# A 4 MB state copy between two DRAM tensors, issued in the prompt's attention instead of in the new tokens' attention

**Trace summary.** The page is one execution under the profiler, slowest core; times in us unless marked ns, Lnnn a source line. Parts: engine busy times, 40 slices in busy tenths (PEclk is TensorE's granted clock), DMA queues, the critical chain, the costliest instruction groups (busy, mean ns, idle before and its releaser), DMA issues. The chain is left out here.

```text
span 2564.4 us, 44988 instructions
## 1 busy us (share of the span) xinstructions
PE 2274.3 (89%) x13982; PEld 1856.0 (72%) x13982; DVE 1213.3 (47%) x1851; ACT 798.7 (31%) x1362; POOL 712.9 (28%) x780
## 2 busy tenths in 40 slices
PE   8999994798886768899899889697999999999998
PEld 2444442698883457677766677486999999999998
DVE  1778775233333246566566666663111111145554
ACT  2122221233330035545455555322111111133332
POOL 1998985565523512122122211000000000000000
PEclk9999997599998879878789999898999999999999
DMA  7688886644448463555265523322111111122200
GB/s 261 204 263 266 253 260 207 148 123 115 113 99 245 89 168 105 145 139 138 80 165 145 136 92 99 110 81 91 46 49 45 45 49 45 46 74 75 73 32 26
DMA packets 322185, 317.03 MB, mean 124 GB/s; under 512 B 132354, under 2 KB 230060, under 8 KB 321668
## 3 DMA queue, kind: packets, MB, share of 16 engines
q1 hardware_dynamic: 255124, 240.17, 31.6%
q0 software_dynamic: 18448, 46.72, 7.5%
q10 hardware_dynamic: 48432, 27.93, 3.9%
HBM read 283.00 MB, written 36.44 MB: 125 GB/s over the span
## 5 line engine op out<-in xcount | busy, mean ns | idle before, releaser
L234 POOL TENSOR_TENSOR key_products<-key_pages,sb_q_rows 128x512 f32<-128x512 f32 x256 | 341.0, 1373 | 83.4 <-DMA key_pages<-in_cache_sb_kv 54.9
L382 PE MATMUL pp<-w_in_sb,xT_sb 128*128 128x512 f32 (+3 forms) x864 | 357.8, 575 | 6.3 <-DMA w_in_sb<-in_w_in 6.3
L2084 PE MATMUL pg<-h_turned_hi,w_gu_hi 128*128 128x344 f32 x1056 | 338.2, 320 | 9.9 <-DVE h_turned_lo L2132 9.9
L2086 PE MATMUL pg<-h_turned_hi,w_gu_lo 128*128 128x344 f32 x1056 | 338.1, 320 | 0.0
L2085 PE MATMUL pg<-h_turned_lo,w_gu_hi 128*128 128x344 f32 x1056 | 337.9, 320 | 0.0
L382 PEld LDWEIGHTS pp<-w_in_sb,xT_sb 128*128 128x128 f32 (+1 forms) x864 | 157.5, 184 | 197.4 <-issue 190.2
L2195 POOL DMA_DIRECT2D out_y_prompt<-y_rows x32 | 17.5, 546 | 905.3 <-DVE y_rows L2253 905.3
L1012 POOL TENSOR_SCALAR late<-late 128x128 f32<-128x128 f32 (+3 forms) x64 | 105.3, 1645 | 525.5 <-DVE late L1259 525.4
L2127 DVE TENSOR_TENSOR w_gu_lo<-late,w_gu_hi 128x512 fp32r<-128x512 f32 x88 | 60.9, 692 | 401.9 <-ACT w_gu_hi L2097 401.9
L2213 PE MATMUL py<-w_down_hi,act_hi 128*128 128x256 f32 x704 | 202.6, 288 | 16.6 <-DVE w_down_lo L2270 16.6
L2084 PEld LDWEIGHTS pg<-h_turned_hi,w_gu_hi 128*128 128x128 f32 x1056 | 199.4, 189 | 10.3 <-issue 9.7
(11 more groups left out here) (297 smaller groups left out, 4757.2 us busy)
## 6 DMA issues: line engine op xcount, KB each, us to landing
key_pages<-in_cache_sb_kv SPq DMA_DIRECT2D x256, 256.0 KB, 3.1
late<-in_cache_sb_kv SPq DMA_DIRECT2D x256, 256.0 KB, 3.0
late<-in_w_gate_up SPq DMA_DIRECT2D x88, 256.0 KB, 2.9
late<-in_cache_nsa_kv POOLq DMA_DIRECT2D x256, 64.0 KB, 2.6
late<-in_cache_nsa_kv SPq DMA_DIRECT2D x256, 64.0 KB, 2.5
late<-in_w_down SPq DMA_DIRECT2D x4, 2816.0 KB, 11.1
w_in_sb<-in_w_in SPq DMA_DIRECT2D x5, 2048.0 KB, 17.3
scratch_T_hi<-turned_hi ACTq DMA_DIRECT2D x8, 896.0 KB
```

The lines of the kernel that those rows point to most:

```text
L234: eng.tensor_tensor(prod[:, m % PR], kr[:, m % KR], qb[:, b % 2], ALU.mult).then_inc(multiplied, 1)
L382: mm = eng.matmul(pp[0:R, m % 4, 0:b - a], xT[:, u, k, 0:R], w[:, k, a:b], start=(k == 0), stop=(k == KT - 1))
L2084: eng.matmul(pg[:, e, c, 0:CW], w_hi[:, h, j, :], hT_hi[:, k, cols], start=k == 0, stop=False)
L2086: mm = eng.matmul(pg[:, e, c, 0:CW], w_lo[:, h, j, :], hT_hi[:, k, cols], start=False, stop=k == KT - 1)
```

**Old kernel.**

| what | us |
|---|---|
| median of three runs | 2556.6 (2553.5 to 2563.56) |
| profiled execution: its time | 2565.99 |
| profiled execution: its span | 2564.4 |
| PE busy in the span | 2274.3 (89%) |
| DVE busy | 1213.3 (47%) |
| ACT busy | 798.7 (31%) |
| POOL busy | 712.9 (28%) |
| the copy of the state is issued at | 792.6 |
| the small copy behind it is issued at | 793.2 |

**Task.**

```python
def layer_step(xp, xs, c_nsa, c_sb, s_win, page_table, ...):
    ...
    q_s, gates_s, nsa_s, win_s, q_sb_s, sb_s = project(rms_norm(xs, g_attn), pos_s, w_in, g_q, g_k)
    ...
    o_cmp_s, o_slc_s = nsa_context(q_s, pos_s, nsa_all, *cmp_w)
    wb = s_win.shape[1]
    win_all = jnp.concatenate([s_win, win_s], axis=1)
    ...
    return (yp, ys, nsa_p, nsa_s, sb_p, sb_s, win_keep_p, win_all[:, dseq:])
```

**Modification.** The two DMAs that write the window state leave GpSimd's stream in `attend_new` and are issued by GpSimd at step 42 of the first body of `attend_prompt` (step 10 of the second head), between two of the loads of the next head. SyncE waits for them at the end of `attend_prompt` instead of at the end of `attend_new`.

```diff
@@ attend_prompt
+        vx_loaded, dec_loaded, ones_set, pool_steps, state_stored = map(sem, (..., "state_stored"))
...
                 store_row(NH - 1)
                 eng.wait_ge(row_stored, 16 * (NH + 1))
+                eng.wait_ge(state_stored, 32)
...
                             load_head(h + 1, 1 - s // H, slice(i, i + 1))
+                        if zero(N) and s == 42:
+                            eng.dma_start(io["win_s_out"][:, 0:WINDOW - 1, :], io["state"][:, 1:WINDOW, :]).then_inc(state_stored, 16)
+                            eng.dma_start(io["win_s_out"][:, WINDOW - 1, :], io["win_new"]).then_inc(state_stored, 16)
@@ attend_new, SyncE
                 eng.wait_ge(o_stored, 64)
-                eng.wait_ge(outs_stored, 32)
@@ attend_new, GpSimd
                 for b in range(0, NB, 2):
                     forced(eng, b)
-                eng.dma_start(io["win_s_out"][:, 0:WINDOW - 1, :], io["state"][:, 1:WINDOW, :]).then_inc(outs_stored, 16)
-                eng.dma_start(io["win_s_out"][:, WINDOW - 1, :], io["win_new"]).then_inc(outs_stored, 16)
                 eng.wait_ge(ids_set, 1)
                 gather(eng, 1, range(NB))
```

More of the change, by code:

```diff
@@ L896, in attend_prompt @@
         orow = sb("o_row", [1, 512])
-        vx_loaded, dec_loaded, ones_set, pool_steps = map(sem, ("vx_loaded", "dec_consts_loaded", "ones_set", "pool_steps"))
+        vx_loaded, dec_loaded, ones_set, pool_steps, state_stored = map(sem, ("vx_loaded", "dec_consts_loaded", "ones_set", "pool_steps", "state_stored"))
         sb_loaded = [sem("sb_head_loaded0"), sem("sb_head_loaded1")]
@@ L1402, in attend_new @@
                  "rows_done", "oh_done", "ids_done", "ids_set", "k_turned", "k_saved", "new_turned", "new_saved", "win_scored", "win_max", "win_exped",
-                 "win_turned", "win_saved", "sel_scored", "sel_max", "sel_exped", "sel_turned", "sel_saved", "o_done", "o_read", "o_ready", "o_stored", "outs_stored")
+                 "win_turned", "win_saved", "sel_scored", "sel_max", "sel_exped", "sel_turned", "sel_saved", "o_done", "o_read", "o_ready", "o_stored")
         (q_spread, pt_set, cmp_scored, cmp_max, cmp_exped, cmp_probs, cmp_turned, cmp_saved, outer_done, base_done,
          rows_done, oh_done, ids_done, ids_set, k_turned, k_saved, new_turned, new_saved, win_scored, win_max, win_exped,
-         win_turned, win_saved, sel_scored, sel_max, sel_exped, sel_turned, sel_saved, o_done, o_read, o_ready, o_stored, outs_stored) = map(sem, names)
+         win_turned, win_saved, sel_scored, sel_max, sel_exped, sel_turned, sel_saved, o_done, o_read, o_ready, o_stored) = map(sem, names)
         GATHERS = [(j, z) for z in range(NG) for j in range(KVH)]
```

**Estimate beforehand.** The prediction took the DMA engines to bound the new tokens' attention for a while, then GpSimd's gather issue to limit the gain. Its sum was 2556.6 - 5.2 + 2 = 2553.4 us, range 2545 to 2562.

**After the run.** New time over old: 1.0069, so slower.

The kernel with the change takes 2574.64 us (median of 4 runs, 2568.41 to 2579.86) against 2555.05 us before (median of 4): the ratio is 1.0069 with a 95% interval of 1.0037 to 1.0102. It is slower by 9 to 26 us (0.37 to 1.02%), and the forecast was 2553.4 us with a range up to 2562; a loss of over 0.5% had been given a chance of 0.09.

What follows compares the result with a forecast made beforehand.

Steps and rivals of the forecast that it cites:

- at most 5.2 of the 12.4 us: New tokens' attention: most of TensorE's 12.4 us wait goes, at most 5.2 us kept, the rest returning as later sequences' waits.
- The bound that was named: New tokens' attention: GpSimd issues 80 gathers, 0.92 us each, until 884.29, so the last keys land not much before 887.4.
- an estimate of 2.5 us: New tokens' attention: about 2.5 us charged in the last keys' landing after GpSimd's last gather, estimated from a 2.27 us wait.
- the ring: Prompt's attention: value pages were said to have some lead from it where the copy meets their stream; 2 us charged.
- the 2 us: Prompt's attention: the cost charged for the copy meeting the stream of value pages, on which TensorE waited only 4.0 us.
- the rejected alternative: Prompt's attention: copy's 24 us full DMA load starves value pages, wait grows 15 us, 2 us kept, 2570 us; chance 0.09.
- -5.2 and +2: Whole kernel: 5.2 us saved in the new tokens' attention, 2 us lost in the prompt's attention, taking 2556.6 to 2553.4 us.

**Why the prediction was wrong.**

The main cause: issued at step 42, the copy makes TensorE wait 21.0 us for value pages (the 256 KB loads, 128 rows of 2,048 bytes each, that SyncE streams for the new tokens' stick-breaking attention), where it waited 3.6 before, and this is more than the 5.6 us that the new tokens' attention gains. The copy of eight sequences goes out as 64 packets of 65,408 bytes, each busy for 2.41 us and eight in flight at a time, and a DMA engine that has one of them lets one 2,048-byte packet of the pages through per long packet (24 against 24 in 7.5 us). With a quarter of the copy left, in the same long packets, the wait was still 18.3 us and the time 2575.74 us; with 99% of the bytes in packets of 7,104 bytes the waits were 10.0 us; with the whole copy twenty steps later there was no such wait and the time was 2554.9 us; and without the copy the time was 2552.47 us, all beside 2557.96 us for the kernel before.

- **That the copy holds back the first gathers, and that its removal saves at most 5.2 of the 12.4 us that TensorE waits for the first selected keys: right, with two streams overlooked.** The stage of the new tokens went from 133.5 to 127.9 us. The 12.43 us at the first sequence are gone, and the waits at four later ones grew from 8.3 to 13.6 us. The bound that was named holds: GpSimd's 80 gathers still start when the ids are there and take 0.92 us each, and the last keys are now turned 1.7 us behind the last of them, where an estimate of 2.5 us had been charged. What the forecast did not say is that SyncE's and ScalarE's gathers were the late ones before, ending 5.6 to 5.8 us behind GpSimd's; without the copy they end ahead of it. The kernel without any copy has the same stage of 127.9 us, and in the three kernels with a changed copy it takes 128.2 to 129.5, so the gain is 4 to 5.6 us.
- **That meeting the value pages costs 2 us, since the ring gives them some lead: this is the step that failed.** The wait grew by 17.4 us (21.0 - 3.6), and the 2 us had not been worked out from any row. Two things were not read. One is the lead at that step: in the trace before, the second group of four pages was consumed at 1025.37 and the third at 1034.32, after a wait of 3.61 us, so the third had no lead left even without the copy. The forecast had read that TensorE waits for pages only 4.0 us in the 240 us around that place, which looked small as a total, but 3.6 of it stood at this very group, which is wanted four steps behind the place where the copy was put. The other is the form of the copy: the trace before shows the same 64 long packets, from 798.06 to 816.41 us, 2.41 us each.
- **That a full load of 24 us could starve the pages when the ring has little lead, with 15 us more wait and 2570 us, at a chance of 0.09 for any loss over 0.5%: the rejected alternative came close in size, 17.4 us and 2574.64 us, and had the little lead right, but its mechanism only in part.** The DMA engines were full at the start of the wait (a share of 1.06 from 1030 to 1035 us) and 0.80 busy to 1040, but from 1040 to 1050 us, with all computing engines idle, their share was 0.50 and 0.37, and with two sequences 0.16 and 0.12. The copy ran for 21.3 us (1026.08 to 1044.95 + 2.41), about what eight packets of 2.41 us and the turns between them take one after another, and not because of 4 MB: with two sequences it ran as long. The landing of pages says the same, a median of 23.6 us against 3.0.
- **The sum.** The forecast added -5.2 and +2. From the traces it is -5.6 + 17.4 = +11.8 us, inside the measured 9 to 26 us. From the first head's row of output to the second's the traces show 86.7 us before, 101.9 after, 100.1 with two sequences, 93.6 with short packets, 86.5 with the copy twenty steps later and 81.9 without it. So after the change 2.2 of the 17.4 us came back within this head: from its fourth group of pages on the same work took 50.7 us against 52.8, at a granted clock of 0.93 against 0.89. The rest of the 19.6 us between the medians is not assigned; heads of the same work differ by several us between executions (the fourth head 91.2 us before and 86.0 after, with no copy beside it in either).

The Trainium skill, DMA: Bandwidth & Descriptors, section Queues, rings and completion order, says that each engine round-robins between queues at packet granularity, and the trace agrees in the turns: 24 long packets of the copy against 24 page packets in 7.5 us, one record to one record. By the Trainium skill, the same page, section Why a DMA increments its semaphore by 16 and not by 1, the number of engines is the largest number up to 16 that divides the slowest dimension of both sides; that would be 8 for eight sequences and 2 for two, and the eight and two long packets in flight and the DMA shares of 0.50 and 0.12 during the wait fit 8/16 and 2/16.

What stays open: the records do not name the engine of a packet, so eight and two engines are read from the packets in flight and the shares and not seen one by one. A copy cut to the 2,048 bytes of the value pages' own packets, or spread over all engines, was not tried. Why the copy delayed SyncE's gathers in the kernel before was not tested by itself.

**What to carry to other kernels.**

Price a bulk DRAM-to-DRAM copy by the packets that it puts in front of others and by how many of them stand on one engine, and not by its bytes alone: a quarter of this copy cost as much as all of it. Put such a copy where the transfers beside it have more lead than the copy's run on its busiest engine (here some 21 us), or cut it into short packets; before choosing the place, look for the step at which the nearest consumer already waits, however small its total. And of a wait that goes when a transfer is moved, part can come back at the next stream that is bound by its issue, so read that stream's last issue for what is kept, as here 5.6 of 12.4 us.

**What the runs showed that was not expected.**

- A DMA can hold others up while the DMA engines are almost idle on average: with two sequences copied, TensorE waited 18.3 us for pages, and in ten of these the mean share was 0.16 and 0.12, two long packets in flight. A page lands with the last of its packets, and the mean share hides that.
- The time to landing that the profile gives for the large copy is here no measure of its end: it says 3.8 us after the change, while the copy's packets run to 1047.4 us, 23.8 us after the issue. The small copy behind it, on the same queue, shows 24.1 us.
- A page can take 22 us to land and cost nothing, as with the copy at step 62: the median landing was 22.0 us there and 23.6 at step 42, with waits of 0 and 21.0 us.
- While TensorE sat idle in the long wait its granted clock fell to 0.50, the 1.2 GHz level, and the first eight matmuls behind it took 1.98 us instead of 1.13. The shorter wait before the change cost the same: 1.97 us at 1034.32.
